# Hybrid attention and RWKV-7 encoder on 8 cores: the order of SyncE's stores and gathers inside a pair of the recurrence

**Trace summary.** How to read it: one execution, slowest core, us unless ns; L and a number is a source line. 1 busy time by engine, 2 the same in 40 slices (tenths; PEclk the granted TensorE clock), 3 DMA queues, 4 the chain that set the end, 5 groups by cost and what they waited for, 6 DMA issues and landing times. The chain is left out here.

```text
span 908.6 us, 20649 instructions; the slowest of 8 cores (894.5 to 908.6 us)
## 1 busy us (share of the span) xinstructions
PE 813.3 (90%) x8582; PEld 732.1 (81%) x8582; DVE 523.8 (58%) x1005; ACT 397.3 (44%) x768; POOL 196.5 (22%) x394
## 2 busy tenths in 40 slices
PE   5899998999958997899888898899897999999995
PEld 4799987998826455677777777889896999999994
DVE  5834476667775314776644432547686866666443
ACT  4422443434434042666644343666454644444341
POOL 4411122121340160645444533000001000000001
PEclk9999998899958998999999999999899899999998
DMA  6522514262230011222121123235464466655651
GB/s 158 131 73 90 175 56 136 66 178 100 71 108 1 26 32 54 65 67 56 30 58 34 34 81 106 54 94 185 137 192 134 137 187 185 186 176 166 198 159 47
DMA packets 58392, 95.94 MB, mean 106 GB/s; under 512 B 27542, under 2 KB 34422, under 8 KB 58172
## 3 DMA queue, kind: packets, MB, share of 16 engines
q1 hardware_dynamic: 57916, 93.56, 35.1%
q0 software_dynamic: 384, 1.07, 0.4%
HBM read 81.35 MB, written 12.47 MB: 103 GB/s over the span
## 5 line engine op out<-in xcount | busy, mean ns | idle before, releaser
L87 PE MATMUL pr_u_ps<-pr_h_hi,pr_whi 128*128 128x258 f32 x456 | 137.2, 301 | 4.4 <-DVE pr_wlo L1233 3.3
L87 PE MATMUL fi_b<-en_h_hi,en_whi 128*128 128x256 f32 x448 | 129.9, 290 | 6.5 <-DVE en_h_lo L2652 5.5
L87 PE MATMUL pr_u_ps<-pr_h_lo,pr_whi 128*128 128x258 f32 x456 | 131.9, 289 | 0.0
L87 PE MATMUL pr_u_ps<-pr_h_hi,pr_wlo 128*128 128x258 f32 x456 | 131.9, 289 | 0.0
L197 DVE TENSOR_TENSOR en_wlo<-spare,en_whi 128x1024 fp32r<-128x1024 f32 (+1 forms) x100 | 119.4, 1198 | 16.6 <-ACT en_whi L192 13.4
L87 PE MATMUL fi_b<-en_h_hi,en_wlo 128*128 128x256 f32 x448 | 128.3, 286 | 0.0
L87 PE MATMUL fi_b<-en_h_lo,en_whi 128*128 128x256 f32 x448 | 128.2, 286 | 0.0
L192 ACT ACTIVATE en_whi<-spare 128x1024 fp32r<-128x1024 f32 (+1 forms) x100 | 103.0, 1031 | 23.1 <-PE fi_b L87 23.0
L87 PEld LDWEIGHTS pr_u_ps<-pr_h_hi,pr_whi 128*128 128x128 f32 x456 | 90.0, 197 | 6.9 <-DVE pr_wlo L1233 4.1
L87 PEld LDWEIGHTS fi_b<-en_h_hi,en_whi 128*128 128x128 f32 x448 | 87.3, 195 | 7.7 <-issue 6.9
L87 PEld LDWEIGHTS pr_u_ps<-pr_h_hi,pr_wlo 128*128 128x128 f32 x456 | 89.9, 197 | 0.7 <-issue 0.5
(11 more groups left out here) (348 smaller groups left out, 1879.7 us busy)
## 6 DMA issues: line engine op xcount, KB each, us to landing
spare<-w_rest SPq DMA_DIRECT2D x92, 512.0 KB, 3.9
pr_w<-w_in SPq DMA_DIRECT2D x21, 512.0 KB, 5.2
uT<-branches SPq DMA_DIRECT2D x9, 512.0 KB, 3.0
pp_work<-xT SPq DMA_DIRECT2D x16, 258.0 KB, 4.3
blocks_a<-rf_abk SPq DMA_DIRECT2D x12, 256.0 KB, 2.1
spare<-w_rest SPq DMA_DIRECT2D x8, 384.0 KB, 4.0
blocks_a<-rw_abk SPq DMA_DIRECT2D x8, 256.0 KB, 2.5
rf_abk<-uT SPq DMA_DIRECT2D x13, 128.0 KB, 2.5
```

The lines of the kernel that those rows point to most:

```text
L87: mm = pe.matmul(out, w[a](k), x[b](k), start=start and k == 0 and part == 0, stop=stop and k == kt - 1 and part == 2)
```

**Old kernel.**

| what | value |
|---|---|
| profiled execution, its own time | 910.69 us |
| span of its slowest core (3) | 908.6 us (the eight: 894.5 to 908.6) |
| TensorE busy | 813.3 us, 90% |
| GpSimd busy | 196.5 us, 22% |
| first spreading of a solution, start | 344.83 us |
| starts of the spreadings in the last six pairs | 441.12, 467.30, 489.24, 513.59, 540.82, 561.27 us |
| TensorE busy in 468 to 490 and in 490 to 512 us | 19.67 and 19.58 of 22 us, granted clock 1.00 |
| TensorE busy in 512 to 534 us | 18.31 of 22 us, granted clock 0.84 |
| store of a front (`blocks_a`), issue to landing | 2.1 us (slots `rf_abk`), 2.5 us (slots `rw_abk`), medians |
| gather of a solution (`Zc`), issue to landing | 2.0 us, median |

**Task.**

```python
def step(S, inp):
    r_t, w_t, k_t, v_t, a_t, b_t = inp
    sa = einsum('bhvk,bhk->bhv', S, a_t)
    S = S * w_t[:, :, None, :] + sa[..., None] * b_t[:, :, None, :] + v_t[..., None] * k_t[:, :, None, :]
    return S, einsum('bhvk,bhk->bhv', S, r_t)
...
for d, rev in enumerate((False, True)):
    y = y + rwkv7_scan(hs(r), hs(decay[:, :, d]), hs(k_dir[:, :, d]), hs(v), -kk, kk * hs(a[:, :, d]), rev)
...
x = x + rms_norm(merged @ w_out, ln_mix_post)
h = rms_norm(x, ln_ffn_pre)
gu = h @ w_ffn_in
f = (silu(gu[..., :D_FF]) * gu[..., D_FF:]) @ w_ffn_out
return x + rms_norm(f, ln_ffn_post)
```

**Modification.** SyncE's calls of one pair are put in another order. The store of the solution of pair m + 1 moves from place 2 to place 1, which is ahead of the store of the even front (made at the end of place 1). The gathers of that solution move from place 4 to place 3, ahead of the store of the odd front (made at the end of place 3). The gathers of the fronts' blocks stay where they were. No transfer is added, dropped or resized, and the other engines' programs are the same.

```diff
                 def at_place(m, i):
-                    if i == 2 and m + 1 < NM:
+                    if i == 1 and m + 1 < NM:
                         send_solution(sp, m + 1)
-                        if 2 * m + AHEAD < NR:
-                            gather_blocks(sp, 2 * m + AHEAD)
-                    if i == 4 and m + 1 < NM:
+                    if i == 2 and 2 * m + AHEAD < NR:
+                        gather_blocks(sp, 2 * m + AHEAD)
+                    if i == 3 and m + 1 < NM:
                         gather_solution(sp, m + 1)
-                        if 2 * m + AHEAD + 1 < NR:
-                            gather_blocks(sp, 2 * m + AHEAD + 1)
+                    if i == 4 and 2 * m + AHEAD + 1 < NR:
+                        gather_blocks(sp, 2 * m + AHEAD + 1)
```

**Predicted.** TensorE was taken to bound the recurrence, only just, ahead of the SyncE loop; 12 us over the last four intervals, less about 2 given back, made about 10 us, to 922 us, 8 times in 10 between 914 and 931.

**Outcome.** New time over old: 1.0079, so slower.

| | before | after |
|---|---|---|
| median | 912.89 us | 919.68 us |
| ratio, 95% interval | | 1.0079 [1.0055, 1.0103] |
| profiled execution, own time | 910.69 us | 917.90 us |
| span of the slowest core | 908.6 us (core 3) | 915.8 us (core 4) |
| first spreading to the last (L2088), median of the 8 cores | 214.4 us | 224.9 us |

The change makes the kernel 0.8% slower, about 7 us. The last two lines of the table come from the same views on each of the 8 cores of the profiled execution.

The account below looks back on a forecast made before the run.

Parts of the forecast that it names:

- the odd front's blocks arrive about 2.6 us later: Odd front's store, issued after the solution's gathers: its blocks arrive about 2.6 us later, delaying GpSimd's solve that much.
- the even front's store put some 3.0 us: Even store, issued behind the solution's store: some 3.0 us (0.55 issuing, 2.5 landing) ahead of the even blocks' gathers.
- the solution's gathers would be freed of the odd store: Late pair on SyncE: the solution's gathers no longer wait for the odd store, saving 1.6 us.
- no slack left at the spreading at 489.24 us: GpSimd's spreading at 489.24 us came 3.6 us after its gathers' issue, so later gathers would delay it directly.
- the two halves: Odd store behind the solution's gathers, 2.6 us; even store behind the solution's store, 3.0 us, less 1.6 us saved.
- the early pairs hide it: Earlier pairs, 24 to 26 us apart with late fronts, hide most of the lengthened loop of about 25 to 28 us.
- The terms that were mis-sized: Last four intervals between spreadings, 21.9, 24.4, 27.2 and 20.5 us, grow by 4, 4, 1 and 3 us, 12 in all.
- the 2 us that TensorE's own order was to give back: TensorE's own order returns about 2 us of the 12 us growth in the last four intervals.
- The rival: Stores land in time, the earlier solution removes TensorE's 3.9 us of waits: 908 us; no separate chance given.

**Why the prediction was right, and where a size was off.**

**The cause.** SyncE hands a front to device memory and gathers its blocks back. Before, other calls of the queue stood between a late pair's store and its gathers, and most of the 2.1 to 2.5 us that a store needs to land passed behind them. The change put both stores directly ahead of their own gathers. SyncE's waits for these landings grew from 8.6 to 32.4 us on the slowest cores. This lengthened the loop of solving, sending, gathering and spreading, which in the last pairs of the recurrence had no slack against TensorE: its wait for the spread solution rose from 2.75 to 9.65 us (median of the cores), the recurrence from 214.4 to 224.9 us, the kernel's time by 0.79% [0.55, 1.03]. Two runs pin it down. With the new order kept, but the gathers reading blocks that had landed long ago, the kernel took 0.9990 [0.9946, 1.0034] of the time before and that wait was 0.3 us. With the old order kept, and SyncE only made to stand until each store had landed, it took 1.0129 [1.0053, 1.0205].

These stores are of 256 KB and landed after 2.1 and 2.5 us (medians of the two kinds of slots, before); the solution's gathers, of 16 KB, after 2.0 us. The Trainium skill's page "DMA: Bandwidth & Descriptors", section "Anatomy of one DMA — SWDGE (gpsimd) path", describes transfers that GpSimd issues and puts their fixed cost at about 2.0 us, most of it until the write is confirmed in memory. The traces of SyncE's transfers agree in size: sixteen times the bytes cost at most 0.5 us more.

**Where the loop grew.** The loop of a pair, from one spreading to the next, in four pieces: sums over the last four intervals, us, medians of the 8 cores of the profiled executions.

| | spreading to start of solve | solve to the solution's store | that store to the solution's gathers | those gathers to spreading |
|---|---|---|---|---|
| before | 6.7 | 48.9 | 17.8 | 17.7 |
| the change | 17.2 | 47.0 | 19.2 | 16.9 |
| solution's store moved, alone | 7.6 | 47.0 | 22.1 | 18.4 |
| solution's gathers moved, alone | 16.9 | 47.1 | 11.7 | 16.8 |
| new order, no landing waited for | 11.6 | 47.0 | 17.1 | 15.7 |

In the whole change nearly all of the growth is the wait for the odd front's blocks ahead of the solve. Not all of it is the landing: with no landing to wait for, the same order still has 4.9 us more there than before, and gets as much back in the other pieces.

**Point by point.**
- The forecast had the odd front's blocks arrive about 2.6 us later, and the solve with them. That was right: in the four intervals the solve began 3.3, 2.3, 2.3 and 2.6 us later after the spreading than before.
- The forecast had the even front's store put some 3.0 us between the solution's store and the even blocks' gathers. The mechanism was right; the size came near in one pair only. From the solution's store to these gathers it took 1.5 us before and 4.1 after in the first of the late intervals, but 3.5 and 3.6 in the second, and 2.0 and 3.3 in the third. In the pair read for the forecast, too, SyncE had waited some 0.5 us for this landing before (from 481.74, when the solution's store was issued, to 482.27 us).
- That the solution's gathers would be freed of the odd store, 1.6 us, was right in that pair: from the even gathers to them it went from 3.3 to 1.7 us; in the next two from 2.3 to 1.7 and from 3.3 to 1.8 us.
- The forecast saw no slack left at the spreading at 489.24 us. Its row names TensorE as what the spreading waited for, not the gathers; they were close behind, and in the change they are what holds it.
- The forecast gave the two halves 2.6 us and, net, 1.4 us. Alone, the solution's gathers moved made a ratio of 1.0018 [0.9968, 1.0069] and +1.6 us of recurrence, the solution's store moved 1.0041 [1.0007, 1.0075] and +5.7 us; together they are +10.5 us, more than the sum. The table shows one reason: with the gathers alone moved, 10.2 us more ahead of the solve is largely paid back by 6.2 us less behind the solution's store, and in the whole change this return is gone.
- That the early pairs hide it was right. New order in the first four pairs alone: 1.0001 [0.9974, 1.0028]; in the later ones alone: 1.0083 [1.0027, 1.0139].
- **The terms that were mis-sized** are those of the last four intervals, forecast at +4, +4, +1 and +3 us, 12 in all. Medians of the 8 cores went from 21.9, 24.0, 24.7, 20.3 to 27.1, 25.3, 25.5, 23.1 us: +5.2, +1.2, +0.8, +2.8, which is 10.0. The second was the miss: as far as its text tells, the forecast used the pieces of the pair before it, but in this one the even gathers already stood 3.5 us behind the solution's store (on core 3 its second part took 1.62 us to issue, and SyncE then stood 1.21 us for the even store's landing), so the 3.0 us were 0.1. On core 3, whose rows it was worked out from, the four changed by +5.0, +1.1, -1.4 and +3.7 us, 8.4 in all. No run shows the 2 us that TensorE's own order was to give back.
- The forecast of 922 us for a measured 919.68 us leaned on 10 us. The timed difference is 6.8 us between the medians, and 5.0 to 9.4 us by the ratio's interval. It also gave the best chance, 0.57, to a loss of over 1%; the ratio is 1.0079, within 1%. The recurrence itself gave 10.5 us in the profiled executions; what brings the time of the slowest core below that was not isolated, so that the final time came this near is in part luck. In those executions the slowest core rose by 7.2 us (908.6 to 915.8), the median one by 11.7 us (901.8 to 913.5).
- What the forecast did not name is the clock. While TensorE stood 3.7 us for the solution, its granted clock fell from 1.00 to 0.50 (2.4 to 1.2 GHz), and the first 4 us of matmuls after the wait ran there: 3.83 us busy for 60 matmuls. The Trainium skill describes this in "TensorE: Matmul & The Clock Gate", section "HAM oscillation — how this bites in real kernels": waits for a DMA let the clock fall, and the next tile of work starts slow. The trace agrees with this; TensorE's wait here was for the spreading, which a DMA held. No run separates the wait from the clock, but the traces allow an estimate. In windows of 1 us from the first spreading to the last, TensorE's idle time rose from 29.0 to 35.4 us, and its busy time weighted by the missing share of the clock from 5.2 to 9.0 us (medians of the 8 cores; the ends of matmuls are modelled). By this about 6 us of the 10.5 are waiting and 4 us the clock. With the old order and SyncE made to wait, the two are 36.7 and 12.6 us.
- The rival, that the solution sent at once would reach TensorE earlier, save the 3.9 us of waits and give 908 us, failed on the landing. With no landing to wait for, the new order did remove the wait (0.3 us left); the time was then 0.9990 [0.9946, 1.0034] of that before, which neither shows such a gain nor excludes it.

**What to carry to other kernels.**

On one issuing queue, a store and the gather that reads it back want an independent call between them: the landing, 2.5 us here, then passes behind work that has to be done anyway. When reordering such a queue, look not only at which transfer comes earlier, but at what now stands directly behind each store, and count the waits for landings per round. Whether it costs is decided where the loop that the queue serves is as long as the busy engine's own time, here the last pairs alone. And add up the loop for each pair by itself: the same move put 2.6 us between two calls in one pair and 0.1 us in the next, where they were already that far apart.

**What the runs showed of the hardware that was not expected.**

- The granted clock fell early in a wait: TensorE's last matmul ended at 490.5 us, the half microsecond from 491.5 already had a mean of 0.57, and the next microsecond 0.50.

```profile
490.50:491.00 0.50, 0.00 (x0) 0.00 (x0) 0.00 (x0) 0.45 (x2) 0.00 (x0) 1.00 0.05 2
491.00:491.50 0.50, 0.00 (x0) 0.00 (x0) 0.00 (x0) 0.00 (x0) 0.00 (x0) 1.00 0.03 2
491.50:492.00 0.50, 0.00 (x0) 0.00 (x0) 0.00 (x0) 0.00 (x0) 0.00 (x0) 0.57 0.17 18
492.00:493.00 1.00, 0.00 (x0) 0.00 (x0) 0.00 (x0) 0.00 (x0) 0.00 (x0) 0.50 0.26 32
```

- Issuing is not of fixed length: four gathers of a solution (16 KB each) took SyncE 1.91 us at 462.74 us and 3.21 us at 488.51 us, on the same core after the change; before, on core 3, they took between 2.11 and 3.50 us in the late pairs. The trace does not say what held them.
